# Two seams between sub-layers of an mLSTM/retention backbone: leading tiles cut at 256 columns, factor rows read in another order

## The edit

The second piece of each leading tile is one matmul of 384 columns (256 to 640), where before it was one of 64 and one of 320; its output bank is laid out 256 and 384 instead of 320 and 320, and the readers of these tiles on ScalarE and VectorE follow that layout. TensorE waits for the halves of the last chunk one after the other, and the fourth tile's first piece goes half ahead and half behind the transposes of chunk 4. In END_STEPS "s" of chunk 4 comes ahead of "u" of chunk 3. The transposes of chunks 0 and 1 come one run (12 matmuls of 512 columns) later. GpSimd reads the rows for the scaling ahead of the writes of the rows for gap 3, and its ring of DMA descriptors is twice as large. A transposition of the conditioning row comes two runs earlier.

```diff
-        TURN_BEHIND = {2: 0, 3: 1, 4: 2}
+        TURN_BEHIND = {(0, 3): 0, (0, 4): 1, (1, 4): 2}
         END_STEPS = (("y", 0), ("x", 0), ("y", 1), ("s", 0), ("x", 1), ("y", 2), ("s", 1), ("u", 0), ("x", 2), ("y", 3),
-                     ("s", 2), ("u", 1), ("x", 3), ("y", 4), ("s", 3), ("u", 2), ("x", 4), ("u", 3), ("s", 4), ("u", 4))
+                     ("s", 2), ("u", 1), ("x", 3), ("y", 4), ("s", 3), ("u", 2), ("x", 4), ("s", 4), ("u", 3), ("u", 4))
...
                     write_rows(2, 1, pre_a[:, 1, :, :])
+                    pool.wait_ge(row_out, 128)
+                    read_pre(2)
                     write_rows(3, 0, post_a[:, 1, :, :])
                     pool.wait_ge(row_out, 160)
-                    read_pre(2)
...
-                        if gap < 3 and c in TURN_BEHIND:
-                            turn_scaled(gap, TURN_BEHIND[c])
+                    if gap < 3 and (i, c) in TURN_BEHIND:
+                        turn_scaled(gap, TURN_BEHIND[i, c])
...
-                def products(m, spans):
+                def products(m, b, ks=range(KT)):
                     w_of = (highs[m // 2], lows[m // 2])
-                    for k in range(KT):
+                    lo, hi = ((0, LEAD), (LEAD, TOK))[b]
+                    for k in ks:
+                        if b == 1 and m == 0 and k % 4 == 0:
+                            pe.wait_ge(ul_tok, 10 * (gap - 1) + 9 + k // 4)
                         at = ats[m % 2] + k * step
                         for n, (w, x) in enumerate(((w_of[0], u_high), (w_of[0], u_low), (w_of[1], u_high))):
-                            for b, lo, hi in spans:
-                                ins = pe.matmul(outs[m][:, b, lo - b * HALF:hi - b * HALF], w[:, at:at + P], x[:, k, lo:hi],
-                                                start=(k == 0 and n == 0), stop=(k == KT - 1 and n == 2))
+                            ins = pe.matmul(outs[m][:, b, 0:hi - lo], w[:, at:at + P], x[:, k, lo:hi],
+                                            start=(k == 0 and n == 0), stop=(k == KT - 1 and n == 2))
...
                 for m in range(2):
-                    products(m, ((0, 0, LEAD),))
+                    products(m, 0)
                 turn_scaled(gap, 3)
                 pe.wait_ge(l_split[1], splits[1].add())
-                products(2, ((0, 0, LEAD),))
+                products(2, 0)
+                products(3, 0, range(0, 4))
                 turn_scaled(gap, 4)
-                products(3, ((0, 0, LEAD),))
-                pe.wait_ge(ul_tok, 10 * (gap - 1) + 10)
+                products(3, 0, range(4, KT))
                 for m in range(4):
-                    products(m, ((0, LEAD, HALF), (1, HALF, TOK))).then_inc(made[m // 2], 1)
+                    products(m, 1).then_inc(made[m // 2], 1)
...
-                        if u == 3 and c == 2:
+                        if u == 3 and c == 0:
                             ada_turn(P_TURN)
...
-    nc = bacc.Bacc("TRN2", target_bir_lowering=False, num_devices=1, dynamic_dma_scratch_size=2048)
+    nc = bacc.Bacc("TRN2", target_bir_lowering=False, num_devices=1, dynamic_dma_scratch_size=4096)
```

More of the change, by code:

```diff
@@ L108, in hybrid_step @@
         wait_here = sb("wait_here", [P, 1])
[L109 to L113, removed]
+        end_mem = sb("end_mem", [P, 5, CH])
+        end_sums, end_base, end_rstd, x_rstd = end_mem[:, 0:2, :], end_mem[:, 2, :], end_mem[:, 3, :], end_mem[:, 4, :]
+        x_sum = tok_rstd
         row_mem = sb("row_mem", [P, 3, D_MODEL])
@@ L1098, in evac_qkv @@
                         out = qk[:, t, :].rearrange("p (b t) -> p b t", b=2)
-                        if led and t >= 2:
-                            a.wait_ge(made[1], outs[1].add())
-                            a.activation(out, lead_more[t - 2], ACT.Copy, scale=DK ** -0.5).then_inc(led_out, 1)
+                        if led:
+                            if t >= 2:
+                                a.wait_ge(made[1], outs[1].add())
+                                src, done = AT[:, 2 * t - 4:2 * t - 2, :], led_out
+                            else:
+                                s = pj(0)
+                                src, done = PJ[:, s, :, :], pj_free[s]
+                            for b, (lo, hi) in enumerate(((0, LEAD), (LEAD, TOK))):
+                                ins = a.activation(qk[:, t, lo:hi], src[:, b, 0:hi - lo], ACT.Copy,
+                                                   scale=1.0 if t < 2 else DK ** -0.5)
+                            ins.then_inc(done, 1)
                         else:
@@ L1289, in convolve @@
                     def convolve(b, src):
-                        a.activation(conv[:, b, :].rearrange("p (b t) -> p b t", b=2), src,
-                                     ACT.Identity, scale=cols[:, ds(t + (COL_CONV + (layer * 3 + 1) * 2 * FT + b * FT), 1)],
-                                     bias=cols[:, ds(t + (COL_CONVB + layer * 2 * FT + b * FT), 1)]).then_inc(conv_begun, 1)
+                        scale = cols[:, ds(t + (COL_CONV + (layer * 3 + 1) * 2 * FT + b * FT), 1)]
+                        bias = cols[:, ds(t + (COL_CONVB + layer * 2 * FT + b * FT), 1)]
+                        if layer == 1 and (led or early):
+                            for half, (lo, hi) in enumerate(((0, LEAD), (LEAD, TOK))):
+                                ins = a.activation(conv[:, b, lo:hi], src[:, half, 0:hi - lo], ACT.Identity, scale=scale, bias=bias)
+                        else:
+                            ins = a.activation(conv[:, b, :].rearrange("p (b t) -> p b t", b=2), src[:, :, 0:HALF],
+                                               ACT.Identity, scale=scale, bias=bias)
+                        ins.then_inc(conv_begun, 1)
                     def gelu():
@@ L1306, in up_pair @@
                                 multiplied_before()
-                            convolve(b, lead_more[b])
+                            convolve(b, AT[:, 2 * b:2 * b + 2, :])
                         gelu()
@@ L1311, in up_pair @@
                         s = pj(s_in)
-                        convolve(0, PJ[:, s, :, 0:HALF])
+                        convolve(0, PJ[:, s, :, :])
                         if early:
@@ L1320, in up_pair @@
                         multiplied_before()
-                        convolve(1, PJ[:, second, :, 0:HALF])
+                        convolve(1, PJ[:, second, :, :])
                         if early:
@@ L1940, in _, with taps @@
                         end_step(2, kind, c, OUT_BANKS[1])
-                def taps(t, b, led=False):
+                def taps(t, b, led=False, early=False):
                     if led:
-                        src, done = lead_more[b], lead_taps
+                        src, done = AT[:, 2 * b:2 * b + 2, :], lead_taps
                     else:
@@ L1948, in taps @@
                         pjn.add()
-                        src, done = PJ[:, s, :, 0:HALF], pj_free[s]
+                        src, done = PJ[:, s, :, :], pj_free[s]
+                    cut = LEAD if layer == 1 and (led or early) else HALF
                     v.wait_ge(conv_begun, cvn.add())
-                    pieces = ((0, 0, 1, PROMPT), (0, PROMPT, (HALF - PROMPT) // GRID_W, GRID_W),
-                              (1, 0, HALF // GRID_W, GRID_W))
+                    pieces = ((0, 0, 1, PROMPT), (0, PROMPT, (cut - PROMPT) // GRID_W, GRID_W),
+                              (1, 0, (TOK - cut) // GRID_W, GRID_W))
                     for tap in (0, 2):
@@ L1957, in taps @@
                             z = src[:, bank, lo:lo + n * w].rearrange("p (r w) -> p r w", w=w)
-                            o = conv[:, b, bank * HALF + lo:bank * HALF + lo + n * w].rearrange("p (r w) -> p r w", w=w)
+                            o = conv[:, b, bank * cut + lo:bank * cut + lo + n * w].rearrange("p (r w) -> p r w", w=w)
                             o, z = (o[:, :, 1:w], z[:, :, 0:w - 1]) if tap == 0 else (o[:, :, 0:w - 1], z[:, :, 1:w])
@@ L1966, in up_pair @@
                 def up_pair(t, tile, slot, led=False, early=False, wide=UNIT):
-                    taps(t, 0, led)
+                    taps(t, 0, led, early)
                     if early:
                         low_weights(slot)
-                    v.wait_ge(*taps(t, 1, led))
+                    v.wait_ge(*taps(t, 1, led, early))
                     v.wait_ge(gelu_ready, gen.add())
```

## What the kernel has to compute

```python
def rmsnorm(x, g):
    y = x * lax.rsqrt(jnp.mean(x * x, axis=-1, keepdims=True) + EPS)
    return y * g

for i in range(DEPTH):                                  # 2 layers
    sh1, sc1, g1, sh2, sc2, g2 = modulation(cond, ada_w[i], ada_b[i])
    u = rmsnorm(x, norm_gain[i, 0]) * (1 + sc1) + sh1
    y = mlstm_mixer(u, ...) if i == 0 else retention_mixer(u, ...)
    x = x + g1 * rmsnorm(y, norm_gain[i, 1])
    u = rmsnorm(x, norm_gain[i, 2]) * (1 + sc2) + sh2
    f = conv_ffn(u, ffn_w_up[i], ffn_conv[i], ffn_conv_b[i], ffn_w_down[i], grid)
    x = x + g2 * rmsnorm(f, norm_gain[i, 3])

def conv_ffn(u, w_up, conv_w, conv_b, w_down, grid):    # w_up 1024 x 5632
    h = dwconv3(rows_of_64(u @ w_up), conv_w, conv_b)   # width 3, within a grid row
    g, up = jnp.split(h, 2, axis=-1)
    return (gelu(g) * up) @ w_down
```

## Baseline

| what | value |
|---|---|
| median of 3 runs | 1964.45 us (1964.24 to 1967.51) |
| profiled execution | 1965.46 us, span 1963.7 us, mean granted clock 0.987 |
| TensorE matmul busy | 1897.6 us, 97% of the span |
| VectorE busy | 918.6 us, 47% |
| ScalarE busy | 631.9 us, 32% |
| share of TensorE in the chain that ended last | 84% |
| share of VectorE in that chain | 7% |
| leading tiles in the trace | seam 1: 892 to 937 us; seam 2: 1480 to 1526 us |

### Profiler output for the unedited kernel

The page is one execution under the profiler, slowest core; times in us unless marked ns, Lnnn a source line. Parts: engine busy times, 40 slices in busy tenths (PEclk is TensorE's granted clock), DMA queues, the critical chain, the costliest instruction groups (busy, mean ns, idle before and its releaser), DMA issues.

```text
span 1963.7 us, 27999 instructions
## 1 busy us (share of the span) xinstructions
PE 1897.6 (97%) x11493; PEld 1710.0 (87%) x11493; DVE 918.6 (47%) x1697; ACT 631.9 (32%) x875; POOL 142.5 (7%) x160
## 2 busy tenths in 40 slices
PE   6999999989999999998999999999979999999998
PEld 5768987769998999878999999997768998899987
DVE  4415446476542556354543343435235563356533
ACT  4323234353332333243322222233134332133312
POOL 3100001400000000021000000010000000000002
PEclk8999999999999999999999999999989999999999
DMA  9843103753422222222232321426421222322221
GB/s 272 336 172 98 54 28 125 250 183 67 126 75 75 70 81 68 83 84 95 70 102 70 103 64 46 123 78 245 163 65 35 74 69 70 97 65 79 71 86 54
DMA packets 189063, 204.65 MB, mean 104 GB/s; under 512 B 7803, under 2 KB 161139, under 8 KB 183987
## 3 DMA queue, kind: packets, MB, share of 16 engines
q1 hardware_dynamic: 177331, 179.55, 29.4%
q0 software_dynamic: 4144, 13.17, 2.0%
q10 hardware_dynamic: 7504, 10.74, 1.6%
HBM read 188.19 MB, written 11.06 MB: 101 GB/s over the span
## 4 chain that ended last, share of the span: by engine, by line
PE 84%; DVE 7%; issue 4%; DMA 2%; POOL 2%; ACT 2%; DVEq 0%; POOLq 0%
PE PJ L2179 40%; PE AT L2209 9%; PE PJ L2407 9%; PE PJ L2209 7%; PE PJ L2378 2%; PE AT L2249 2%; PE AT L2158 1%; PE AT L2605 1%; PE PJ L2190 1%; PE PJ L2249 1%; PE AT L2621 1%; DVE h_both L1515 1%; PE AT L2618 1%; DVE uT L1498 1%; PE AT L2443 1%
## 5 line engine op out<-in xcount | busy, mean ns | idle before, releaser
L2179 PE MATMUL PJ<-h_both,w_high 128*128 128x320 f32 x3584 | 674.6, 310 | 0.0
L2179 PEld LDWEIGHTS PJ<-h_both,w_high 128*128 128x128 f32 x3584 | 562.4, 188 | 3.0 <-issue 1.7
L1960 DVE SCALAR_TENSOR_TENSOR sq<-PJ,cols,sq 128x127 f32<-128x127 f32 (+2 forms) x504 | 189.0, 430 | 245.2 <-ACT sq L1290 234.2
L2179 PE MATMUL PJ<-h_both,w_low 128*128 128x320 f32 x1280 | 291.6, 309 | 0.0
L1546 DVE TENSOR_TENSOR w_low<-ring,w_high 128x2048 fp32r<-128x2048 f32 (+1 forms) x66 | 147.3, 2232 | 168.4 <-ACT w_high L953 168.4
L2179 PEld LDWEIGHTS PJ<-h_both,w_low 128*128 128x128 f32 x1280 | 214.1, 188 | 0.0
L953 ACT ACTIVATE w_high<-ring 128x2048 fp32r<-128x2048 f32 (+1 forms) x66 | 122.6, 1857 | 174.6 <-PE PJ L2209 111.0
L2407 PE MATMUL PJ<-w_high,h_both 128*128 128x256 f32 (+1 forms) x672 | 161.2, 331 | 0.0
L1560 DVE TENSOR_TENSOR ring_low<-ring,w_high 128x2048 fp32r<-128x2048 f32 x36 | 82.3, 2286 | 140.5 <-ACT w_high L971 139.5
L1290 ACT ACTIVATE sq<-PJ,cols 128x640 f32<-128x640 f32 x84 | 74.4, 886 | 202.0 <-PE PJ L2179 194.2
L2407 PEld LDWEIGHTS PJ<-w_high,h_both 128*128 128x128 f32 x672 | 115.3, 191 | 16.5 <-issue 5.2
(11 more groups left out here) (344 smaller groups left out, 2755.5 us busy)
## 6 DMA issues: line engine op xcount, KB each, us to landing
ring<-in_ffn_w_up SPq DMA_DIRECT2D x88, 512.0 KB, 5.1
ring<-in_ret_w_in SPq DMA_DIRECT2D x24, 1024.0 KB, 7.7
hT<-in_ada_w SPq DMA_DIRECT2D x22, 1024.0 KB, 5.9
ring<-in_ffn_w_down SPq DMA_DIRECT2D x40, 512.0 KB, 4.3
ring<-in_ml_w_in SPq DMA_DIRECT2D x12, 1024.0 KB, 9.6
turn<-in_ada_w SPq DMA_DIRECT2D x10, 1024.0 KB, 6.6
ring<-in_ret_w_out SPq DMA_DIRECT2D x6, 1024.0 KB, 5.0
turn<-in_ada_w SPq DMA_DIRECT2D x8, 512.0 KB, 8.1
```

The source lines that it names most:

```text
L1960: ins = v.scalar_tensor_tensor(o, z, scalar, o, ALU.mult, ALU.add)
L2179: ins = pe.matmul(PJ[:, s, b, 0:HALF], w[:, at + k * step:at + k * step + P], x[:, k, b * HALF:(b + 1) * HALF], start=(k == 0 and n == 0), ...
```

## Timing with the edit

Change in run time: -1.8%.

The changed kernel takes 1930.77 us (median of 4 runs, 1927.77 to 1931.46) against 1964.35 us for the kernel before in the same rounds: 33.6 us less. The ratio is 0.9824, with a 95% interval of 0.9807 to 0.9841: about 1.8% faster, clear of the noise. The profiled execution has a span of 1929.6 us against 1963.7 us.

A forecast was written before the change was run, and what follows sets the result against it. TensorE was taken as the limit away from the seams, with finishing matmuls and the VectorE and ScalarE chunk chain at seams 1 and 2. Savings of 15 + 11 + 5 = 31 us, less about 1 us, gave 1934 us, range 1925 to 1946.

The forecast's parts named there:

- the three sources: At seams 1 and 2: shorter second pieces 15 us, start of seam 2 11 us, tails 5 us.
- a term for the clock: Start of seam 2: matmuls behind the stretch at clock 0.61 ran slow too, worth about 1 us more.
- fewer matmuls in the second pieces: Leading tiles, both seams: 96 pairs a seam become single matmuls of 384 columns, saving 7.6 us a seam, 15 us in all.
- The start of seam 2: TensorE's 10.2 us wait for the first scaled chunk goes, plus about 1 us of slow matmuls: 11 us.
- reading ahead of two scattered writes: Seam 2: brings the rows of factors in time, where VectorE stood 13.8 us for them; part of the 11 us.
- Transposes one run later: With rows in time, leaves TensorE's wait at seam 2 at nothing; costs or gives about 1 us at seam 1.
- The tail of the chunk chain: Both seams: scaling chunk 4 before the split of chunk 3 brings the last chunk about 2.5 us earlier, 5 us.
- shorter cover and low clocks: Loss of about 1 us to shorter cover for weight splits and second pieces starting at a low clock.
- the way to the slower side: Early conditioning row stalls TensorE, late transposes hold the chunk chain that sets seam ends: about 1970 us; slower given 0.03.

## Looking back

### Why the prediction was right, and where it was not

The time forecast was 1934 us and the measured one is 1930.8 us. The direction, the three sources and the first two sizes held. One cause was drawn too narrowly, one part credited with a gain has none in the changed kernel, a term for the clock stood in the wrong place, and the tail was sized too small.

- **Main cause: fewer matmuls in the second pieces.** The forecast was 15 us for both seams, with 0.252 us for a pair of 64 and 320 columns and an estimated 0.173 us for one matmul of 384. The trace shows 0.173 us. With the pieces alone put back to 64 and 320 columns the kernel took 1945.6 us for 1930.8, so they are worth 14.8 us of the 33.6. The same columns are computed either way; what costs is the short matmul beside the long one. The pair takes 12.40/48 = 0.258 us in the chain of waits; the forecast's 0.252 us came from a count that took in matmuls at the edges of its stretch, and with 0.258 us its sum would be 16 us. Twenty-four matmuls of 320 columns by themselves take 3.52 us, 0.147 us each, which leaves 0.111 us for the one of 64 columns. From 320 to 384 columns the pace grows by 0.026 us only, which is what 64 columns are worth in a longer matmul. In the trace the weight loads of the pairs start by turns 0.11 and 0.15 us apart. The Trainium skill, "TensorE: Matmul & The Clock Gate", section "LDWEIGHTS (loading the stationary operand)", puts a weight load at P / 1.2 ns whatever the rows, which gives an estimate of 107 ns for 128 columns; the 0.111 us agrees. That the short matmul is paced by its weight load fits all of this, but no run changed the load alone.

- **The start of seam 2.** The forecast was 11 us: 10.2 us of TensorE standing for the first scaled chunk while VectorE waited 13.8 us for the rows of factors, and about 1 us of low clock behind it. With everything that touches the rows put back the kernel took 1941.0 us, so the part is worth 10.3 us. The total held, and the two terms in part by luck. What comes back is the later start of the chunk chain on VectorE, 10.8 us (1447.59 for 1436.76 us with the rows put back). The matmuls behind TensorE's wait did run at the lower clock in the kernel before, 0.51 from 1464 to 1470 us (a stretch behind the rows that the forecast gave for it), but in the changed kernel this term is nothing: with and without the rows put back, 38.8 us lie between VectorE's first step and the first second piece. The forecast gave the part to reading ahead of two scattered writes, which was too narrow. Done alone in the kernel before, this does give 11.4 us (1953.2 for 1964.6 us), of which 1.1 us lies in the 24 matmuls behind the last transposes of the seam, where the clock was 0.88 for 0.62. But undone alone in the changed kernel it costs 0.3 us (1931.0 us), because three of the four scattered writes are issued at once where with the smaller ring they stood 9 to 10 us apart, and the conditioning row comes earlier, so that the read is out at 1421.6 us even behind all four writes. The size of the ring was passed over in the forecast. Ring and earlier row were not tried each alone. From the two traces with the read behind all four writes an estimate can be made: with ring and row put back too, VectorE got the rows about 9 us too late (it stood 11.85 us, and 2.69 us of that it would have waited for ScalarE). The larger ring brought the read 12 us closer to the first write (30.4 for 42.5 us), and the earlier row brought the first write 6.5 us forward (1391.2 for 1397.7 us). By this estimate the ring would have been enough by itself and the row not.

- **Where those writes stood.** In the profile this was "issue", 8.7 to 10.2 us before each write but the first with the smaller ring, and none between the first three with the larger one, where the fourth still stood 18.2 us. The Trainium skill, "DMA: Bandwidth & Descriptors", section "SWDGE vs HWDGE vs iDMA", says that DMAs of GpSimd have their descriptors computed in software and appended to rings in SBUF which the DMA engines drain. This case's traces agree, with the 9 us between the first writes that vanish where the ring is doubled.

- **Transposes one run later.** The forecast had them help remove the wait at seam 2 and cost or give about 1 us at seam 1. The help at seam 2 did not show: with the transposes put back alone the time is 1931.2 us, a difference of 0.4 us that is not to be told from nothing, and at seam 2 TensorE waits at most 1.0 us at a time in either order once the rows are in time. At seam 1 the wait moved from 1.87 us ahead of chunk 1's transposes to 2.73 us ahead of chunk 2's. Beside the old tail the later transposes may be worth something: with the tail alone put back TensorE's wait at seam 1 is 3.4 us at a clock of 1.00, where the kernel before had 4.1 us and 0.73 behind it (908 to 912 us), and seam 1 took 1.4 us longer there (44.8 for 43.4 us from VectorE's first step to the first second piece).

- **The tail of the chunk chain.** The forecast was 2.5 us at each seam, 5 us, for scaling chunk 4 ahead of the split of chunk 3. With the tail put back the kernel took 1937.1 us, 6.4 us more. The mechanism was right and the term was sized too small. The scaling comes 3.1 us earlier in the chain at each seam. At seam 2 another 2.3 us come from what was left out, the clock: behind TensorE's wait of 4.1 us it is 0.61 in the mean of 6 us, and 24 matmuls of 256 columns took 4.46 us; at seam 1, where the wait was 3.4 us and the clock stayed at 1.00, nothing was lost behind the scaling. Put back, the tail stretches seam 2 by 5.4 us and seam 1 by 3.0 us, 8.4 us together by the traces.

- **Nothing was given back.** The forecast took off 1 us for shorter cover and low clocks and set 1970 us as the way to the slower side, by a conditioning row that stalls TensorE and a chunk chain that keeps hold of the seam's end. The parts undone sum to 14.8 + 10.3 + 6.4 + 0.4 = 31.9 us of the 33.6 us. The rest is inside the uncertainty of about 3 us of each comparison. From the end of seam 1 to the start of seam 2 TensorE waited 2.7 us before and 3.9 us after, so the earlier conditioning row cost at most about 1 us.

### What to carry to other kernels

Where a tile is finished in pieces, avoid a short remainder. In this case the pace went with the columns from 256 to 512 (0.120, 0.147, 0.173 and 0.230 us for 256, 320, 384 and 512), but 64 columns beside a longer matmul cost 0.111 us. Lay the bank out so that the remainder is one long matmul, and price the change by the distance between starts, not by the recorded durations. Where a wait ends in a DMA, follow it back through the issuing engine: an "issue" gap between its DMAs can mean that room for descriptors, and not the data, is late. When a change brings several cures for one wait, undoing one of them shows nothing; undo all of them together and try one alone. Measure a cure within its seam as well, from the chain's first step to its last, since whole executions differ by more.

### What the runs showed of the hardware that was not expected

- A matmul of 64 columns with its own weights adds 0.111 us to one of 320, which costs 0.147 us by itself, although a record shows 0.19 and 0.39 us for them in this stretch. The 0.111 us is a difference, 0.258 - 0.147 us, and not read from one record.
- Doubling the memory for DMA descriptors from 2048 to 4096 (the conditioning row came earlier in the same comparison) turned four writes 10 to 11 us apart into three back to back; the fourth then stood 18.24 us. With all four writes ahead of the read, the read followed the first write by 30.4 us with the larger memory and by 42.5 us with the smaller one, so about 12 us were won, less than the two gaps of 9 and 10 us that vanished.
- One idle stretch of 4.1 us cost TensorE about 1.6 us more in the 24 matmuls behind it (4.46 us, against 2.86 us for two times the 12 in 1.43 us), at a granted clock of 0.61 in the mean: matmuls of 256 columns were 0.21 us apart at the lower level of 1.2 GHz up to 1480.6 us and 0.12 us behind it. At seam 1 of the same kernel TensorE stood 3.4 us and its clock stayed at 1.00.
